# More projection work ahead of the software pipeline of a hybrid decoder layer, and weights stored as long runs

**Trace summary.** One profiled execution on the slowest core, in us unless ns is written; L12 is line 12 of the kernel. 1 busy time (PEld: TensorE's weight loads), 2 busy tenths in 40 slices (PEclk: granted clock), 3 DMA queues, 4 the chain that ended last, 5 costly groups with the idle time before them and its releaser, 6 DMA issues.

```text
span 554.1 us, 11691 instructions; the slowest of 8 cores (548.6 to 554.1 us)
## 1 busy us (share of the span) xinstructions
PE 499.5 (90%) x3165; PEld 245.0 (44%) x3224; DVE 357.0 (64%) x990; ACT 336.6 (61%) x578; POOL 162.4 (29%) x257
## 2 busy tenths in 40 slices
PE   1787798799999999999999999999999999997764
PEld 1343463444454444544454445444454445443331
DVE  2332753568556866788658856686668767775585
ACT  4152625778467866787677756776667656675411
POOL 4620520234213421234223421342224314232131
PEclk9989989899999999999999999999999999997899
DMA  8999995452734555456442664255445322222234
GB/s 190 182 224 261 180 211 88 77 153 77 156 91 98 133 134 134 125 132 126 134 134 71 132 158 109 86 135 153 115 134 126 104 77 77 80 75 76 77 118 187
DMA packets 52081, 71.09 MB, mean 128 GB/s; under 512 B 28977, under 2 KB 38321, under 8 KB 52018
## 3 DMA queue, kind: packets, MB, share of 16 engines
q1 hardware_dynamic: 41042, 59.34, 39.6%
q0 software_dynamic: 10976, 11.01, 13.0%
HBM read 56.18 MB, written 16.78 MB: 132 GB/s over the span
## 4 chain that ended last, share of the span: by engine, by line
PE 64%; DVE 10%; issue 8%; DMA 7%; ACT 5%; POOL 3%; SPq 1%; DVEq 0%; POOLq 0%; ACTq 0%
PE bk L322 29%; PE bk L490 15%; PE bk L329 8%; DMA sb_xa<-x 4%; PE bk L338 2%; DVE sb_vhat L807 2%; PE bk L416 2%; DMA sb_hT<-sb_xs 2%; ACT sb_junk L593 2%; DVE sb_xs L765 2%; DVE sb_tO L881 2%; POOL sb_rs L1035 2%; DMA sb_gpost<-gpost 1%; PE bk L459 1%; ACT L606 1%
## 5 line engine op out<-in xcount | busy, mean ns | idle before, releaser
L322 PE MATMUL bk<-sb_hT,sb_win_bf 128*128 128x512 bf16 x1051 | 255.0, 385 | 8.2 <-DVE sb_hT L775 3.2
L322 PEld LDWEIGHTS bk<-sb_hT,sb_win_bf 128*128 128x128 bf16 x1088 | 100.9, 99 | 115.8 <-issue 16.7
L490 PE MATMUL bk<-sb_wout_bf,sb_yT 128*128 128x512 bf16 x499 | 121.7, 386 | 8.9 <-DVE sb_tO L881 6.0
L1043 POOL TENSOR_TENSOR sb_yT<-sb_tA,sb_gu 128x512 bf16<-128x512 f32 x32 | 50.2, 1569 | 93.6 <-DVE sb_tA L826 81.8
L490 PEld LDWEIGHTS bk<-sb_wout_bf,sb_yT 128*128 128x128 bf16 x512 | 47.8, 99 | 67.6 <-issue 18.1
L881 DVE TENSOR_TENSOR sb_tO<-bk,sb_gpost 128x512 f32<-128x512 f32 x64 | 44.0, 688 | 48.0 <-ACT sb_junk L672 46.6
L672 ACT ACTIVATE sb_junk<-bk 128x512 bf16<-128x512 f32 x64 | 38.3, 598 | 55.7 <-PE bk L490 52.5
L329 PE MATMUL bk<-sb_win_bf,sb_hT 128*128 128x512 bf16 x247 | 58.3, 380 | 0.7 <-issue 0.3
L887 DVE SCALAR_TENSOR_TENSOR sb_xd<-sb_tO,sb_r,sb_xd 128x1024 f32<-128x1024 f32 x32 | 41.1, 1284 | 13.9 <-POOL sb_r L1055 10.7
L836 DVE TENSOR_TENSOR sb_E<-sb_E,sb_EBT 128x512 bf16<-128x512 f32 (+1 forms) x64 | 44.8, 743 | 0.1
L826 DVE SCALAR_TENSOR_TENSOR sb_tA<-bk,sb_vgcol,sb_biasA 128x128 f32<-128x128 f32 x128 | 36.0, 344 | 8.6 <-PE bk L428 8.6
(11 more groups left out here) (85 smaller groups left out, 589.2 us busy)
## 6 DMA issues: line engine op xcount, KB each, us to landing
sb_xd<-x SPq DMA_DIRECT2D x32, 512.0 KB, 4.3
out<-sb_xd SPq DMA_DIRECT2D x32, 512.0 KB, 3.4
sb_xa<-x SPq DMA_DIRECT2D x28, 512.0 KB, 5.4
sb_win_bf<-win POOLq DMA_DIRECT2D x4, 1024.0 KB, 33.7
sb_xa<-x POOLq DMA_DIRECT2D x4, 512.0 KB, 17.5
sb_xa<-mem SPq DMA_DIRECT2D x4, 512.0 KB, 9.1
sb_wout_bf<-wout POOLq DMA_DIRECT2D x2, 1024.0 KB, 18.3
sb_wmem_bf<-wmem POOLq DMA_DIRECT2D x1, 1024.0 KB, 28.2
```

The costliest lines, as they stand in the source:

```text
L322: r = q.matmul(out=o[:], lhsT=win_bf[:, k, col:col + P], rhs=hT[s % 2][:, k, :], start=(k == 0), stop=(k == 7))
L490: r = q.matmul(out=o[:], lhsT=yT[n % 3][:, k, :], rhs=wout_bf[:, k, half * 512:(half + 1) * 512], start=(k == 0), stop=(k == 7))
L1043: q.tensor_tensor(out=yT[n % 3][:, 0:4, :], in0=tA[n % 2][:].rearrange("p (g c) -> p g c", g=4), in1=gu[s % 2][:, :, t * P:(t + 1) * P], o ...
```

**Old kernel.**

| what | value |
|---|---|
| time, median of 3 runs | 554.84 us (552.71 to 555.57) |
| the profiled execution's own time | 555.65 us |
| its span, slowest core (all cores 548.6 to 554.1) | 554.1 us |
| TensorE busy | 499.5 us (90%) |
| VectorE busy | 357.0 us (64%) |
| ScalarE busy | 336.6 us (61%) |
| GpSimd busy | 162.4 us (29%) |
| matmuls of `feat` (L322), 1051 on record | 255.0 us busy, so 1.94 us for a group of eight |
| DMA, GpSimd's queue | 10976 packets, 11.01 MB |

**Reference program.**

```python
h = rms_norm(x, pre_norm_g)
proj = h @ w_in                                    # 1024 -> 2816
a_u, a_v, sq, sk, sv, mq, z = jnp.split(proj, split_at, axis=-1)
y_a = chunked_spatial_gating(jax.nn.gelu(a_u), jax.nn.gelu(a_v), ...)   # chunks of 128, 4 groups of 128 channels
y_b = sliding_window_attention(sq, sk, sv, attn_sinks, rel_bias)        # 4 heads of 64, window 128
mk, mv = jnp.split(rms_norm(mem, mem_norm_g) @ w_mem_kv, 2, axis=-1)
y_c = memory_cross_attention(mq, mk, mv)           # 4 heads of 64, 256 memory rows
y = jnp.concatenate([y_a, y_b, y_c], axis=-1) * jax.nn.silu(z)
x = x + rms_norm(y @ w_out, post_norm_g)
```

**Modification.** 38 groups stand ahead of the steps instead of 28. Superblock 0's gate values move ahead of its u groups and superblock 1's u, v, window V and two z groups move ahead of the memory's work, so steps -1, 0 and 1 keep two groups each. The statistics of the gate values move with them in the lists of VectorE and GpSimd: those of superblock 0 stand ahead of the normalisation of tiles 4 to 7, those of superblock 1 among that of the memory's tiles. Every weight piece is stored on the host so that a partition's values are one run, and has a tile of its own; the first piece is issued behind the arrival of x's second tile, and the loads of tiles 4 to 7 behind a fourth piece. The masks are loaded for one head and broadcast. A gelu on a small tile stands first on ScalarE. In the last two steps that carry a second tile's logits, the first half's square stands ahead of the step's groups.

```diff
@@ -27,12 +27,12 @@
 G_U = (8, 9, 10, 13)
 G_Z = (18, 19, 20, 21, 14, 15, 16, 17)
 
-PRO = ([(0, j) for j in (0, 1, 2, 3, 5) + G_U] + [(1, j) for j in (0, 1, 2, 3, 5)] + [(0, j) for j in G_V]
-       + [(0, j) for j in (7, 14, 15, 16, 17, 18, 19, 20, 21)] + [(1, 4)])
+PRO = ([(0, j) for j in (0, 1, 2, 3, 5) + G_V + G_U + (7,)] + [(1, j) for j in (0, 1, 2, 3, 5) + G_U + G_V + (7,)]
+       + [(0, j) for j in G_Z[4:8]] + [(1, j) for j in G_Z[4:6]] + [(0, j) for j in G_Z[0:4]])
 LAST = 27
 
-PIECES = [(896, 1152), (512, 896), (0, 512), (2176, 2688), (2688, 2816), (1664, 2176), (1152, 1664)]
-FIRST = (0, 2, 8, 4, 7, 14, 18)
+PIECES = [(896, 1152), (512, 896), (2176, 2688), (0, 512), (2688, 2816), (1664, 2176), (1152, 1664)]
+FIRST = (0, 2, 4, 8, 7, 14, 18)
 T_DMA = 8
 
...
@@ -43,6 +43,8 @@
 
 def step_groups(k):
 
+    if k < 2:
+        return [(1, j) for j in (18 + 2 * k, 19 + 2 * k)]
     if k < 4 * NS - 10:
         s, part = divmod(k + 6, 4)
         return [(s, j) for j in range(G_STEP[part], G_STEP[part + 1])]
...
-    win_d = din("win", [D, INW])
-    wout_d = din("wout", [D, D])
-    wmem_d = din("wmem", [D, 512])
+
+    win_d = [din(f"win{j}", [P, 8 * (c1 - c0)]) for j, (c0, c1) in enumerate(PIECES)]
+    wout_d = [din(f"wout{h}", [P, 4096]) for h in range(2)]
+    wmem_d = din("wmem", [P, 4096])
...
+    cmask_d = din("cmask", [P, P])
...
+    emask_d = din("emask", [P, 256])
...
-    win_v = win_d.rearrange("(k p) c -> p k c", p=P)
-    wout_v = wout_d.rearrange("(k p) c -> p k c", p=P)
-    wmem_v = wmem_d.rearrange("(k p) c -> p k c", p=P)
+    def win_cols(k, col, n):
+
+        for j, (c0, c1) in enumerate(PIECES):
+            if c0 <= col < c1:
+                return win_bf[j][:, k, col - c0:col - c0 + n]
...
@@ -259,13 +267,14 @@
                 q.wait_ge(d_out[n % 2], 16 * (n // 2))
             else:
                 q.wait_ge(v_bias, 1)
+                q.wait_ge(v_ebt, 2)
             q.dma_start(out=xd[n % 2][:], in_=x_d[n * P:(n + 1) * P, :]).then_inc(d_xd[n % 2], 16)
 
         load_x(q, 0)
         q.dma_start(out=ident_f, in_=ident_d).then_inc(d_ident, 16)
+        q.dma_start(out=gpre[:], in_=gpre_d).then_inc(d_gpre, 16)
         for n in range(1, 4):
             load_x(q, n)
-        q.dma_start(out=gpre[:], in_=gpre_d).then_inc(d_gpre, 16)
         q.dma_start(out=gmem[:], in_=gmem_d).then_inc(d_gmem, 16)
         for i in range(4):
...
@@ -275,8 +284,7 @@
         q.dma_start(out=vbcol[:], in_=vbcol_d).then_inc(d_vbcol, 16)
         q.dma_start(out=EBT[:], in_=ebias_d).then_inc(d_ebias, 16)
         q.dma_start(out=esink[:], in_=sinks_d).then_inc(d_sinks, 16)
-        for h in range(2):
-            q.dma_start(out=tA[h][:], in_=emask_d[:, h * 512:(h + 1) * 512]).then_inc(d_emask[h], 16)
+        q.dma_start(out=emask_f, in_=emask_d).then_inc(d_emask, 16)
         load_x(q, 8)
...
         q.wait_ge(v_ident, 1)
         for ja in range(4):
             transposes(ja)
-        for j in (0, 1, 2, 3, 5):
+        for j in (0, 1, 2, 3, 5) + G_V:
             project(0, j)
         project(0, G_U[0])
         project(0, G_U[1])
@@ -513,19 +521,15 @@
         project(0, G_U[3])
         transposes(6)
         transposes(7)
-        for j in (0, 1, 2, 3, 5):
+        project(0, G_SV)
+        for j in (0, 1, 2, 3, 5) + G_U + G_V:
             project(1, j)
-        for j in G_V:
-            project(0, j)
-        project(0, G_SV)
-        project(0, G_Z[4])
-        project(0, G_Z[5])
-        transposes(8)
-        transposes(9)
-        project(0, G_Z[6])
-        transposes(10)
+        for i, (s, j) in enumerate(((1, G_SV), (0, G_Z[4]), (0, G_Z[5]), (0, G_Z[6]))):
+            transposes(8 + i)
+            project(s, j)
         project(0, G_Z[7])
-        transposes(11)
+        for c in range(4, 6):
+            project(1, G_Z[c])
         mem_kv(0)
         mem_kv(1)
         project(0, G_Z[0])
@@ -536,7 +540,6 @@
         project(0, G_Z[3])
         mem_logits(0, 1)
         spatial_bias()
-        project(1, G_V[0])
         for k in range(-1, LAST + 1):
             g, n = step_groups(k), k + 1
...
@@ -554,7 +557,8 @@
             if w1 is not None:
                 window_logits(w1)
             window_values(n)
-            project(*g[2])
+            if len(g) > 2:
+                project(*g[2])
             mem_values(n)
             if len(g) > 3:
...
             q.activation(out=junk[:, 0:512], in_=out_bank(n, half)[:], func=AF.Square, scale=1.0 / 32,
                          accum_out=ss2[n % 2][:, half:half + 1]).then_inc(a_sq2, 1)
 
+
+        q.wait_ge(g_mh, 1)
+        q.activation(out=warm[:], in_=mhalf[:], func=AF.Gelu_apprx_tanh)
         for ja in range(4):
             square(ja)
-        for j in (0, 1, 2, 3, 5):
+        for j in (0, 1, 2, 3, 5) + G_V:
             project(0, j)
         for i in range(4):
+            project(0, G_U[i])
             square(4 + i)
-            project(0, G_U[i])
+        project(0, G_SV)
         for j in (0, 1, 2, 3, 5):
             project(1, j)
-        for t in range(4):
-            project(0, G_V[t])
-        square(8)
-        project(0, G_SV)
-        square(9)
-        project(0, G_Z[4])
-        square(10)
-        project(0, G_Z[5])
-        square(11)
-        project(0, G_Z[6])
-        project(0, G_Z[7])
+        for j in G_U:
+            project(1, j)
+        for i, j in enumerate(G_V):
+            project(1, j)
+            square(8 + i)
+        project(1, G_SV)
+        for c in range(4, 8):
+            project(0, G_Z[c])
+        for c in range(4, 6):
+            project(1, G_Z[c])
         mem_k(0)
         mem_k(1)
...
             if w1 is not None:
                 window_exp(w1, 0)
                 window_exp(w1, 1)
+
+                out_square(k, 0)
             project(*g[0])
             project(*g[1])
             if n is not None:
                 square(seq_x(n), 2 * max(k, 0))
-            if k >= 0:
+            if k >= 0 and w1 is None:
                 out_square(k, 0)
-            project(*g[2])
+            if len(g) > 2:
+                project(*g[2])
             if len(g) > 3:
                 project(*g[3])
...
         q.wait_ge(d_ident, 16)
         q.tensor_copy(out=ident_bf[:], in_=ident_f).then_inc(v_ident, 1)
         normalise(0)
-        normalise(1)
         q.wait_ge(d_gpre, 16)
         hT_out(0)
+        normalise(1)
         normalise(2)
         hT_out(1)
         normalise(3)
         hT_out(2)
         hT_out(3)
+        stats(0)
+        stats(1)
+        vhat_out(0)
+        stats(2)
+        vhat_out(1)
+        stats(3)
+        vhat_out(2)
+        vhat_out(3)
         normalise(4)
         normalise(5)
         hT_out(4)
@@ -914,18 +931,18 @@
         normalise(7)
         hT_out(6)
         hT_out(7)
-        stats(0)
-        stats(1)
-        vhat_out(0)
-        vhat_out(1)
-        stats(2)
-        stats(3)
-        vhat_out(2)
-        vhat_out(3)
         q.wait_ge(d_gmem, 16)
+        stats(4)
+        stats(5)
+        vhat_out(4)
+        stats(6)
+        vhat_out(5)
         normalise(8)
+        stats(7)
+        vhat_out(6)
         normalise(9)
         hT_out(8)
+        vhat_out(7)
         normalise(10)
         hT_out(9)
...
         mem_v(1)
         q.wait_ge(d_wsT, 16)
         q.wait_ge(d_cmask, 16)
-        q.tensor_tensor(out=wsm, in0=wsT_f, in1=cmask_f, op=ALU.mult).then_inc(v_wsm, 1)
+        q.tensor_tensor(out=wsm.rearrange("p (g c) -> p g c", g=4), in0=wsT_f.rearrange("p (g c) -> p g c", g=4),
+                        in1=cmask_f.unsqueeze(1).to_broadcast([P, 4, P]), op=ALU.mult).then_inc(v_wsm, 1)
         q.wait_ge(v_wsm, 1)
         q.tensor_copy(out=wsT_bf[:], in_=wsm).then_inc(v_wsT, 1)
         gate_z(0, 0)
         gate_z(0, 1)
         q.wait_ge(a_const, 1)
+        q.wait_ge(d_emask, 16)
+        mask = emask_f.rearrange("p (j c) -> p j c", j=2).unsqueeze(2).to_broadcast([P, 2, 2, P])
         for h in range(2):
-            hs = slice(h * 512, (h + 1) * 512)
-            q.wait_ge(d_emask[h], 16)
-            q.tensor_tensor(out=EBT[:, hs], in0=EBT[:, hs], in1=tA[h][:], op=ALU.mult).then_inc(v_ebt, 1)
+            e = EBT[:, h * 512:(h + 1) * 512].rearrange("p (j g c) -> p j g c", j=2, g=2)
+            q.tensor_tensor(out=e, in0=e, in1=mask, op=ALU.mult).then_inc(v_ebt, 1)
         window_bias(0, 0)
         window_bias(0, 1)
...
 
     def gpsimd(q):
         def load_win(j):
-            c0, c1 = PIECES[j]
-            q.dma_start(out=win_bf[:, :, c0:c1], in_=win_v[:, :, c0:c1]).then_inc(d_win[j], 16)
+            q.dma_start(out=win_bf[j][:].rearrange("p k c -> p (k c)"), in_=win_d[j]).then_inc(d_win[j], 16)
 
         def rms(ja):
...
-        q.memset(mhalf[:], -0.5)
-
-        q.wait_ge(d_xa[0], 16)
+        q.memset(mhalf[:], -0.5).then_inc(g_mh, 1)
+
+        rms(0)
+        q.wait_ge(d_xa[1], 16)
         load_win(0)
+        rms(1)
         load_win(1)
-        for ja in range(4):
-            rms(ja)
+        rms(2)
```

(73 more changed lines are left out.)

**Forecast.** TensorE was taken to bound the kernel once the steps run full; 3 (memory's wait) + 1.5 (masks, runs, table) - 2 (idle in steps -1 to 1) gave about 2.5 to 3 us gained, 552 us, 544 to 558 in 8 of 10 cases.

**Effect.** Slower: a run takes 4.2% more time than it did.

The changed kernel took 577.55 us (median of 4 runs, 577.3 to 602.2) against 554.38 us before: a ratio of 1.042 (95% interval 1.0383 to 1.0457), about 23 us slower. The highest of the four runs lies in the slower state that executions on all cores sometimes have; it has no part in the ratio. The forecast was 552 us.

A forecast was written before the change was run, and what follows sets the result against it.

The forecast's parts named there:

- Some 2 us more idle in these steps: Steps -1 to 1, left with two groups each: VectorE and the softmax and DMA transpose chain take charge, costing some 2 us.
- Five more groups were to cover the statistics of the gate values: Start, superblock 0: statistics take 12 us, tile 4 normalised near 43 us; five groups, about 9.7 us, keep TensorE's wait similar.
- The memory's wait should shrink, for about 3 us: Start, before the steps: TensorE's wait for the memory's normalised tiles gets shorter, a gain of about 3 us.
- The masks, the longer runs and the early gelu table may give 1 to 2 us: Start: mask loading, longer weight runs and the gelu table loaded early gain 1 to 2 us, summed as 1.5.
- The way to the other side: Superblock 1 delayed 4 us beyond the groups' cover, thin steps idle 5 us more: 560 us; slower by over 0.5%: 0.27.

**Why the prediction was wrong.**

The forecast was 552 us, a gain of 2.5 to 3 us; the kernel took 577.55 us, 4.2% more than before. The main cause is that the steps -1 to 1 had a length of their own that TensorE's work did not set. (A step does the attention of one tile of 128 rows. Four tiles are a superblock; its input projection is 22 groups of matmuls, the u groups, the gate values and the window's V among them.) Ten groups were moved out of the three steps, 17.3 us of matmuls, and they became only 2.6 us shorter (47.16 to 44.59 us). With these groups put back, and the rest as changed, the kernel took 563.86 us and the three steps 46.87 us. The second cause is the order of the first superblock, which delayed the second by 8.9 us more than the groups in between take. With that order put back alone the kernel took 570.37 us. With both put back, and only the weights' storage, the masks, the early table and some small reorderings left, it took 554.78 us, a ratio of 0.9976 to the kernel before.

- **"Some 2 us more idle in these steps"** is the step that failed. Lost were 14.7 us in the trace, and 15.5 us by the times of the kernels with and without the thin steps. I named VectorE and the chain through softmax and transposes as what would be in charge, but the only number I had was VectorE's busy time (28.09 of 40 us), and I never added up the chain. An engine's busy time is the length of a step only if the engine can work without waiting. Here each step is a loop: logits, exponentials and table loads (1.28 us each) on ScalarE, a square, a scaling on VectorE, and the output projection's second half through the one PSUM bank that its first half leaves; and beside it the square, power, normalisation and transpose by DMA of one tile of x. The engines were far from full in the thin steps (of 44.59 us VectorE was busy 24.82, ScalarE 26.28, GpSimd 9.22), and still the steps got hardly shorter. TensorE's waits there were for the output's scaling (6.4 us), the attention's results (4.3) and the exponentials (3.3).
- **A new place for the groups was no gain by itself, because nothing came after them.** No later groups took the place of those that left steps -1 to 1: the third superblock starts when tile 11 is normalised and transposed, and the lists give each step one tile, so this falls in step 1. With the load of the last normalisation's gain issued early the kernel took 575.23 us. With the output's square moved up besides, the wait for the output fell from 6.4 to 0.4 us, a wait of 5.3 us for tile 11's transpose took its place at the start of step 2, and the time was the same (575.39 us). So two chains set the length between them. That the first can be broken is shown; whether breaking both would have saved the change was not tried. In this kernel 17.3 us of work that lay beside such chains cost 15.5 us when it was moved ahead of them.
- **The idle time itself was only part of it.** TensorE idled 14.5 us of the three steps instead of 5.3 (length less busy time), 9.2 us more. The other 5.5 us are longer busy time, most of it slower matmuls: it fell from 41.87 to 30.10 us where ten groups of 1.73 us less would leave 24.6, and the granted clock fell from 0.96 to 0.80. I had no term for the clock.
- **Five more groups were to cover the statistics of the gate values, so that TensorE's wait for tile 4 stays about as long.** That was miscounted. Only four of the five stand ahead of tile 4's transposes; the fifth (the window's V) stands behind those of tile 7. TensorE's groups ran out at 40.8 us instead of 32.9, 7.9 us later, while tile 4 was normalised at 46.63 us, where I had put 43 and the kernel before 33.93. So it idled 6.82 us instead of 2.05. What I had not seen at all is a knot in the lists: tile 6's square stood behind ScalarE's copy of the third u group, and that group stood behind the transposes of tile 4 on TensorE. VectorE idled 5.07 us for it. With the four squares ahead of the u copies the kernel took 572.0 us, 5.5 us less.
- **"The memory's wait should shrink, for about 3 us"** did not hold: TensorE's transposes waited 4.57 us for the memory's first tile (2.67 before), which again stood behind gate values, those of the second superblock. Between the start of the second superblock and the steps 0.4 us were lost beyond the added groups.
- **"The masks, the longer runs and the early gelu table may give 1 to 2 us"** came out as a number by luck. With these and some small reorderings alone the ratio was 0.9976 (0.9954 to 0.9998), 1.3 us with an interval from 0.1 to 2.6. But they were meant to shorten the start, and the start did not get shorter: step -1 began about 3 us later than before (101.2 and 98.0 us, medians of the cores in the two traces). What made up for it came in the steps, and its cause stays open.
- The way to the other side that I named (4 us from the delay, 5 us more from the thin steps, 560 us) had both mechanisms and less than half of the size: they cost about 9 and 15.5 us.

**What to carry to other kernels.**

Before work is moved out of a step of a pipeline, ask how long the step lasts without it: follow the loop from one step's start to the next through the lists of all engines, since the step can be far longer than the busy time of its fullest engine (here 44.59 us against 30.10 of TensorE and 26.28 of ScalarE). If later work cannot take the freed place (here a superblock that needs four tiles at one per step), the moved work is added to the time. When groups change places in one engine's list, look in the other lists for an instruction that now stands behind something that waits for it.

**What the runs showed of the hardware.**

Behind short waits TensorE's matmuls ran at half speed. In the thin steps of the changed kernel the same eight matmuls took 1.89 us or nearly twice that, by TensorE's timeline (start, length, work, idle before):

```profile
136.15 0.38 PE L476 MATMUL bk<-sb_ident_bf,sb_ybc 128*128 128x128 bf16 x4 [0.96 <-DVE sb_ybc L869]
...
136.97 3.38 PE L330 MATMUL bk<-sb_hT,sb_win_bf 128*128 128x512 bf16 x8
...
151.15 3.42 PE L498 MATMUL bk<-sb_wout_bf,sb_yT 128*128 128x512 bf16 x8 [3.96 <-DVE sb_tO L890]
...
156.79 1.89 PE L330 MATMUL bk<-sb_hT,sb_win_bf 128*128 128x512 bf16 x8
```

The group at 136.97 us ran near the lower of the clock's two levels (1.2 GHz): the granted clock from 136.97 to 140.13 us was 0.54. Ahead of it TensorE had waited 2.18, 1.09 and 0.96 us, with little work between the last two. The half at 151.15 us had a granted clock of 0.53 (to 154.50 us), after waits of 1.67 and 3.96 us with 0.38 us of work between them. The group at 156.79 us, ahead of which TensorE had worked from 151.15 us on with no wait over 0.16 us, ran at the higher level (2.4 GHz), with a granted clock of 1.00 to 158.60 us. Over the three steps the granted clock was 0.80. Whether the slower matmuls made the steps longer, or only filled time that the chains set anyway, is not shown: with the first superblock as before the clock was 0.85 and the three steps took 44.46 us on the slowest core. In the Trainium skill, the page "TensorE: Matmul & The Clock Gate", section "What's actually happening", says that the throttled state is the default and that activity releases it; the trace agrees, with 0.80 where TensorE was busy 30.10 of 44.59 us and 1.00 where, later in the same kernel (420 to 520 us), it was busy 98.61 of 100 us.
